# A hybrid attention and RWKV layer on eight cores: RMS inverse norms applied to the projections' results in place of x, and x and w_ada loaded in four turns

## The diff under test

x no longer gets its norm before the products. The slots multiply with AM*x alone (split in HH and HL), and two more columns, which hold the shift BM, give each slot's product with the shift (BIAS). A new VectorE step, `scaled`, multiplies a slot's result in PSUM by the inverse norms into SBUF and takes the bias off at halo columns that don't exist; the bias is added again in ScalarE's centre tap (times the sum of the taps) or copy. x and w_ada arrive interleaved in four turns, with the sum of squares carried along, and the norms are summed, inverted and spread between the last blocks of slots 0 and 1. Slots 0 and 1 take turns block by block to the end. The "norm" and "vt" jobs stand behind the next slot's products and no more at its k = 6. GpSimd makes the core's own h (HO) from HH + HL in four steps. A slot's PSUM banks are free after `scaled` and no more after both side taps. The gate's first row buffer is K0.

```diff
-        HH, HL = sb("HH", [P, KD, XW], F32R), sb("HL", [P, KD, XW], F32R)
+        XE = XW + 2
+        HH, HL = sb("HH", [P, KD, XE], F32R), sb("HL", [P, KD, XE], F32R)
...
-        MODS = SCRATCH[:, 0:HALF]
+        MODS = LEFT[:, in_left * D + XW + KD * 32:][:, 0:HALF]
+        SCALED = SCRATCH[:, :]
...
-                for k in range(KD):
-                    sp.dma_start(X[:, k, :], xt[k * P:(k + 1) * P, :]).then_inc(s_x[k], 16)
-                sp.dma_start(CST[:, 0:P], consts[:, 0:P]).then_inc(s_ident, 16)
                 for part in range(PARTS):
+                    for k in range(part * K_OF_PART, (part + 1) * K_OF_PART):
+                        sp.dma_start(X[:, k, :], xt[k * P:(k + 1) * P, :]).then_inc(s_x[k], 16)
                     for k in range(KD):
                         rows = w_ada[k * P:(k + 1) * P, 0:2 * D].rearrange("p (s h n) -> p s h n", s=2, h=PARTS)[:, :, part]
                         sp.dma_start(WA[part * KD + k].rearrange("p (s n) -> p s n", s=2), rows).then_inc(s_ada[part * KD + k], 16)
-                    for n in range(part * 2 // (PARTS // 2), min((part + 1) * 2 // (PARTS // 2), 2)):
-                        sp.dma_start(WR[:, n], w_slots[n]).then_inc(s_w[n], 16)
+                    if part == 0:
+                        sp.dma_start(CST[:, 0:P], consts[:, 0:P]).then_inc(s_ident, 16)
+                        for n in range(2):
+                            sp.dma_start(WR[:, n], w_slots[n]).then_inc(s_w[n], 16)
...
+                pool.wait_ge(d_hl, KD)
+                of_own = lambda a: a[:, :, XW - HALO:XW].bitcast(F32)
+                pool.tensor_tensor(HO, of_own(HH), of_own(HL), ALU.add).then_inc(g_ho, 1)
+                pool.wait_ge(g_ho, 1)
+                pool.wait_ge(a_rc, len(QUADS_SPREAD))
+                pool.tensor_tensor(HO, HO, RSTD[:, XW - HALO:XW].unsqueeze(1).broadcast_to((P, KD, HALO)), ALU.mult).then_inc(g_ho, 1)
+                pool.wait_ge(g_ho, 2)
+                pool.tensor_tensor(HO, HO, BM[:, :].unsqueeze(2).broadcast_to((P, KD, HALO)), ALU.add).then_inc(g_ho, 1)
+                pool.wait_ge(g_ho, 3)
+                ends, here = HO[:, :, 0:HALO:HALO - 1], prms("halo", 2 * (NP - 1), 2).unsqueeze(1).broadcast_to((P, KD, 2))
+                pool.tensor_tensor(ends, ends, here, ALU.mult).then_inc(g_ho, 1)
...
-                act.wait_ge(p_sq, 1)
-                act.activation(RS4, PS[:, 7, 0:QUAD], ACT.Sqrt, scale=1.0 / D, bias=prm("eps_norm")).then_inc(a_rs, 1)
-                act.wait_ge(p_rs, 1)
-                act.activation(by_quad(RSTD[:, :]), PS[:, 2:6, 0:QUAD], ACT.Copy).then_inc(a_rc, 1)
+                def norms_taken(turn):
+                    act.wait_ge(p_rs, turn + 1)
+                    for u, j in enumerate(QUADS_SPREAD[turn]):
+                        last = act.activation(RSTD[:, quad(j)], PS[:, 7 - u, 0:QUAD], ACT.Copy)
+                    last.then_inc(a_rc, 1)
...
-                def modulate(k):
-                    act.wait_ge(d_xn, k + 1)
-                    act.activation(X[:, k], X[:, k], ACT.Identity, scale=AM[:, k:k + 1], bias=BM[:, k:k + 1]).then_inc(a_h, 1)
-
                 def h_high(k):
-                    act.wait_ge(d_h, k + 1)
-                    act.activation(HH[:, k], X[:, k], ACT.Copy).then_inc(a_hh, 1)
+                    act.activation(HH[:, k, 0:XW], X[:, k], ACT.Copy, scale=AM[:, k:k + 1]).then_inc(a_hh, 1)
                 for part in range(PARTS):
+                    ks = slice(part * K_OF_PART, (part + 1) * K_OF_PART)
+                    for k in range(ks.start, ks.stop):
+                        squared(k)
                     modulations(part)
                     if part == 0:
                         high(0)
+                    if part == PARTS - 1:
+                        act.wait_ge(p_sq, 1)
+                        act.activation(RS4, PS[:, 6, 0:QUAD], ACT.Sqrt, scale=1.0 / D, bias=prm("eps_norm")).then_inc(a_rs, 1)
                     act.wait_ge(d_mod, part + 1)
-                    first, end = part * K_OF_PART, (part + 1) * K_OF_PART
-                    modulate(first + 1)
-                    for k in range(first, end, 2):
+                    act.activation(HH[:, ks, XW:XE], BM[:, ks].unsqueeze(2).broadcast_to((P, K_OF_PART, 2)), ACT.Copy)
+                    for k in range(ks.start, ks.stop):
                         h_high(k)
-                        if k + 3 < end:
-                            modulate(k + 3)
-                        h_high(k + 1)
-                        if k == 0:
-                            high(1)
-                act.activation(HO[:, :, :], X[:, :, XW - HALO:XW], ACT.Copy).then_inc(a_ho, 1)
+                    if part == 0:
+                        high(1)
+                for turn in range(len(QUADS_SPREAD)):
+                    norms_taken(turn)
+
+                chunks_of_slot = SCALED.rearrange("p (c n) -> p c n", n=HALO)[:, :, 1:CH + 1]
 
                 def centre(n, dst):
-                    act.wait_ge(p_mm, n + 1)
+                    act.wait_ge(d_y, n + 1)
                     act.wait_ge(d_hl, KD)
-                    act.wait_ge(a_ho, 1)
-                    b = slot_banks(n)
-                    act.activation(dst[:, 0:6 * CH].rearrange("p (a c n) -> p a c n", a=2, c=3),
-                                   PS[:, b:b + 2, 0:390].rearrange("p a (c n) -> p a c n", n=HALO)[:, :, :, 1:CH + 1], ACT.Copy, scale=prm("tap_c", n))
-                    act.activation(dst[:, 6 * CH:8 * CH].rearrange("p (c n) -> p c n", c=2),
-                                   PS[:, b + 2, 0:260].rearrange("p (c n) -> p c n", n=HALO)[:, :, 1:CH + 1], ACT.Copy, scale=prm("tap_c", n)).then_inc(a_cen, 1)
+                    act.activation(dst.rearrange("p (c n) -> p c n", n=CH), chunks_of_slot, ACT.Identity, scale=prm("tap_c", n), bias=BIAS[:, 1:2]).then_inc(a_cen, 1)
...
-                        act.wait_ge(p_mm, n + 1)
+                        act.wait_ge(d_y, n + 1)
+                        act.wait_ge(g_gate, KD)
                         dst = K0 if n == SHIFTED else VB[0][:, 0:T]
-                        b = slot_banks(n)
-                        act.activation(dst[:, 0:6 * CH].rearrange("p (a c n) -> p a c n", a=2, c=3),
-                                       PS[:, b:b + 2, 0:390].rearrange("p a (c n) -> p a c n", n=HALO)[:, :, :, 1:CH + 1], ACT.Copy)
-                        act.activation(dst[:, 6 * CH:8 * CH].rearrange("p (c n) -> p c n", c=2),
-                                       PS[:, b + 2, 0:260].rearrange("p (c n) -> p c n", n=HALO)[:, :, 1:CH + 1], ACT.Copy).then_inc(a_kv, 1)
+                        act.activation(dst.rearrange("p (c n) -> p c n", n=CH), chunks_of_slot, ACT.Identity, bias=BIAS[:, 0:1]).then_inc(a_kv, 1)
...
+                def square_added(k):
                     dve.wait_ge(a_sq, k + 1)
                     if k > 1:
                         dve.wait_ge(d_sq, k - 1)
                     dve.tensor_tensor(SUMSQ, SUMSQ, SQX[k % 2], ALU.add).then_inc(d_sq, 1)
...
                 def h_low(k):
                     dve.wait_ge(a_hh, k + 1)
-                    dve.tensor_tensor(HL[:, k], X[:, k], HH[:, k].bitcast(F32), ALU.subtract).then_inc(d_hl, 1)
-                x_normed(0, KD if PARTS == 2 else 2)
+                    dve.scalar_tensor_tensor(out=HL[:, k, 0:XW], in0=X[:, k], scalar=AM[:, k:k + 1], in1=HH[:, k, 0:XW].bitcast(F32), op0=ALU.mult, op1=ALU.subtract).then_inc(d_hl, 1)
                 for part in range(PARTS):
+                    ks = slice(part * K_OF_PART, (part + 1) * K_OF_PART)
+                    for k in range(max(ks.start, 1), ks.stop):
+                        square_added(k)
                     modulations(part)
-                    first, end = part * K_OF_PART, (part + 1) * K_OF_PART
-                    modulate(first)
-                    edges(first)
-                    for k in range(first + 1, end, 2):
-                        edges(k)
-                        if k + 1 < end:
-                            modulate(k + 1)
-                        h_low(k - 1)
-                        if k + 1 < end:
-                            edges(k + 1)
-                        h_low(k)
-                    if PARTS > 2:
-                        x_normed(end, end + K_OF_PART)
+                    dve.wait_ge(a_hh, ks.start + 1)
+                    dve.tensor_tensor(HL[:, ks, XW:XE], BM[:, ks].unsqueeze(2).broadcast_to((P, K_OF_PART, 2)), HH[:, ks, XW:XE].bitcast(F32), ALU.subtract)
+                    h_low(ks.start)
+                    if part == PARTS - 1:
+                        dve.wait_ge(a_rs, 1)
+                        dve.reciprocal(RS4, RS4).then_inc(d_rs, 1)
+                    h_low(ks.start + 1)
+
+                def scaled(n):
+                    dve.wait_ge(p_mm, n + 1)
+                    if n:
+                        dve.wait_ge(d_y, n)
+                        dve.wait_ge(d_conv, min(n, SHIFTED))
+                    b = slot_banks(n)
```

(126 more changed lines are left out.)

## The computation

```python
mod = einsum('bd,de->be', silu(c), w_ada) + b_ada
shift, scale, gate = split(mod, 3)
h = rms_norm(x, g_pre) * (1.0 + scale) + shift      # x (1, 1024, 1024)
proj = h @ w_in                                     # 23 column blocks ("slots") of 128 in use
q, k, v, g_att, rwkv_in, g_rwkv = split(proj)
rwkv_in = centered_shift(rwkv_in, shift_taps)       # taps[0]*x[t-1] + taps[1]*x[t] + taps[2]*x[t+1]
y_att = axial_gqa_attention(q, k, v)                # q, k normed per head, rotary
y_rwkv = bidir_rwkv7(rwkv_in)                       # two scans
m = concat([y_att * silu(g_att), y_rwkv * silu(g_rwkv)]) @ w_out
out = x + gate * rms_norm(m, g_post)
```

## Where the time went without the edit

| | us |
|---|---|
| median of 2 runs | 562.93 (561.17 to 564.68) |
| profiled execution | 564.85 |
| span of its slowest core (core 7) | 563.1 (cores 550.4 to 563.1) |
| busy: TensorE / VectorE / ScalarE / GpSimd | 473.2 / 351.3 / 218.3 / 218.8 |
| the slots' matmuls (L719), busy on HH / on HL | 105.1 / 56.8 |
| TensorE busy in 24 to 40, 40 to 60, 60 to 80 us | 13.46, 19.04, 17.91 |
| TensorE busy in each 20 us from 80 to 180 | 19.75 to 19.79 |
| TensorE busy in 200 to 220, 220 to 240 | 14.82, 8.33 |
| one high part of a slot's weights (L356), low part (L300) | 1.06, 2.49 |
| one h_high (L370, 1040 columns), reciprocal of 260 columns (L541) | 1.06, 1.78 |

### Profiler output for the unedited kernel

How to read it: one execution, slowest core, us unless ns; L and a number is a source line. 1 busy time by engine, 2 the same in 40 slices (tenths; PEclk the granted TensorE clock), 3 DMA queues, 4 the chain that set the end, 5 groups by cost and what they waited for, 6 DMA issues and landing times.

```text
span 563.1 us, 10565 instructions; the slowest of 8 cores (550.4 to 563.1 us)
## 1 busy us (share of the span) xinstructions
PE 473.2 (84%) x4314; PEld 381.0 (68%) x4314; DVE 351.3 (62%) x580; ACT 218.3 (39%) x472; POOL 218.8 (39%) x299
## 2 busy tenths in 40 slices
PE   0289999999999975579878997789898899999973
PEld 0146799999999964356546786668787778668851
DVE  2577563756648159676647588888889644274543
ACT  3445374333233215457313553455543312222211
POOL 0030048444444011000189605994598488600000
PEclk9989999999999999799769998898999999999995
DMA  8999512525341260512102321011103203003000
GB/s 222 289 297 281 188 39 74 159 84 178 97 148 79 80 225 15 168 28 51 36 0 76 103 66 29 1 30 31 29 1 142 85 3 113 2 1 115 2 1 38
DMA packets 23969, 50.80 MB, mean 90 GB/s; under 512 B 2032, under 2 KB 13808, under 8 KB 23920
## 3 DMA queue, kind: packets, MB, share of 16 engines
q1 hardware_dynamic: 23920, 50.12, 28.0%
HBM read 44.34 MB, written 5.77 MB: 89 GB/s over the span
## 4 chain that ended last, share of the span: by engine, by line
PE 33%; DVE 14%; POOL 7%; issue 3%; ACT 2%; DVEq 0%; POOLq 0%; ACTq 0%
PE PS L1651 6%; POOL XS L1183 3%; POOL TMP L1181 3%; PE PS L1249 3%; PE PS L1395 2%; PE PS L1660 2%; PE PS L1916 2%; DVE INV L1197 2%; PE PS L1638 2%; DVE MX L1312 2%; PE PS L1374 2%; PE PS L1122 2%; PE PS L1075 1%; PE PS L930 1%; DVE INV L1318 1%
## 5 line engine op out<-in xcount | busy, mean ns | idle before, releaser
L719 PE MATMUL PS<-HH,SPLIT 128*128 128x390 f32 x528 | 105.1, 329 | 2.3 <-ACT HH L370 1.2
L719 PEld LDWEIGHTS PS<-HH,SPLIT 128*128 128x128 f32 x528 | 86.1, 190 | 7.6 <-issue 7.4
L1183 POOL TENSOR_TENSOR XS<-XS,TMP 128x31 f32<-128x31 f32 (+15 forms) x124 | 73.8, 595 | 9.7
L1181 POOL TENSOR_TENSOR TMP<-NT,XS 128x31 f32<-128x31 f32 (+15 forms) x124 | 69.6, 561 | 9.7
L300 POOL TENSOR_TENSOR SPLIT<-WR,SPLIT 128x1024 fp32r<-128x1024 f32 x11 | 27.3, 2484 | 106.1 <-ACT SPLIT L356 106.1
L1577 DVE TENSOR_TENSOR PLACE<-PS,RH 128x512 f32<-128x512 f32 (+1 forms) x60 | 37.0, 632 | 40.7 <-PE PS L1651 40.6
L719 PE MATMUL PS<-HL,SPLIT 128*128 128x390 f32 (+1 forms) x264 | 56.8, 323 | 1.0 <-DVE HL L574 1.0
L598 DVE SCALAR_TENSOR_TENSOR X<-PS,PRM,X 128x128 f32<-128x128 f32 x72 | 19.4, 343 | 44.8 <-ACT X L394 44.8
L1651 PE MATMUL PS<-PLACE 128*128 128x128 f32 x288 | 44.2, 296 | 2.0 <-DVE PLACE L1577 2.0
L719 PEld LDWEIGHTS PS<-HL,SPLIT 128*128 128x128 f32 x264 | 43.3, 191 | 1.5 <-DVE HL L574 1.5
L609 DVE RECIPROCAL X<-X 128x1024 f32<-128x1024 f32 (+1 forms) x6 | 36.1, 6012 | 12.5 <-ACT X L404 12.4
(11 more groups left out here) (269 smaller groups left out, 1027.8 us busy)
## 6 DMA issues: line engine op xcount, KB each, us to landing
WR<-in_w_slots SPq DMA_DIRECT2D x19, 512.0 KB, 5.0
LEFT<-in_w_ada SPq DMA_DIRECT2D x24, 256.0 KB, 9.1
keys<-X SPq DMA_DIRECT2D x8, 576.0 KB, 3.5
KR<-keys SPq DMA_DIRECT2D x12, 384.0 KB, 3.6
X<-in_xt SPq DMA_DIRECT2D x8, 520.0 KB, 11.1
RSTD<-in_w_ada SPq DMA_DIRECT2D x4, 512.0 KB, 3.9
LEFT<-in_w_ada SPq DMA_DIRECT2D x4, 512.0 KB, 4.8
SA<-in_w_slots SPq DMA_DIRECT2D x8, 256.0 KB, 3.9
```

The costliest lines, as they stand in the source:

```text
L719: m = pe.matmul(PS[:, slot_banks(n) + b, 0:hi - lo], w[:, n % 2, k, :], h[:, k, lo:hi], start=(k == 0 and term == 0), stop=(k == KD - 1 an ...
L1181: link(pool.tensor_tensor(t, NT[:, j + 1:32, j].unsqueeze(2).broadcast_to((P, low, left)), XS[:, j, 0:left].unsqueeze(1).broadcast_to((P, ...
L1183: step = pool.tensor_tensor(XS[:, j + 1:32, 0:left], XS[:, j + 1:32, 0:left], t, ALU.add)
```

## Timing with the edit

New time over old: 1.092, so slower.

The changed kernel takes 616.21 us (median of 11 runs, 613.05 to 636.26) against 563.42 us before (median of 10); the ratio is 1.092, 95% interval 1.089 to 1.096. It is 52.8 us slower, where 559.9 us was forecast. The ratio is taken without those executions in which the cores of one die ran longer than the other's at a lower granted clock.

A forecast was written before the change was run, and what follows sets the result against it. The prediction took TensorE to bound the first stage, with transfers limiting its first two slots. From 562.9 us it took 8 off, added 4.5 and 0.5, and got 560, stated as 559.9 us, between 552.5 and 565.5.

The forecast's parts named there:

- later slots hold VectorE about 20 of 27 us a pair: Slots after the start: VectorE is busy about 20 of 27 us per two slots, so TensorE should stay full.
- TensorE no longer waits for x, but the transfers bound the first two slots: Start of first stage: the 23.98 us wait goes, last w_ada row lands near 51 us, third slot starts at 69; gain 8 us.
- where 66 was forecast: First stage: the second slot (slot 1) was put to end at 66 us, slot 0 at 64 us.
- split behind the spread of the norms as forecast: Before the third slot: its weights are split, 1.06 and 2.49 us, behind slot 0's end and the norms' spread: 69 us.
- TensorE waits once, behind the third slot, for the key squares of the slot before: After the third slot's products, near 81 us: TensorE waits for slot 1's key squares until about 85 us; 4 to 5 us lost.
- where about 85 was forecast: Behind the third slot: slot 1's key squares come after scaling, taps, tanh and copies, at about 85 us.
- The rival that the forecast named: First stage: the longer chain to squared keys stalls TensorE 2 us in eight slots, 575 us; slower by over 2% given 0.04.
- The end of the stage swallows the extra VectorE work: End of first stage: the key product's 6.11 us idle wait swallows most of the extra 2 us; 0.5 us added.

## Afterwards

### Why the prediction was wrong

The step that failed is the forecast that later slots hold VectorE about 20 of 27 us a pair, so that TensorE stays full. It priced the taps as before, 2.16 us a pass. The main cause: the change moved the side taps' input from PSUM to SBUF, so that VectorE's taps now have both inputs in SBUF, and such an operation waits while GpSimd's operation runs. Eight left taps that took 2.16 us beside GpSimd now take 7.12 us, and a pair of slots takes 34.25 us in place of 26.12. With the scaled result kept in PSUM (its banks are then free only after the side taps), and all else as in the change, the kernel takes 569.2 us, 47 us less than the change's 616.2 and 0.6% over the kernel before it. With GpSimd's multiplications and sums of seven gate rows cut to one column, and nothing else touched, it takes 586.9 us in one run.

The Trainium skill, "SBUF — State Buffer", section "SBUF: two separate sides", states that VectorE and GpSimd share a pair of SBUF ports as an exclusive lock, and that a VectorE operation with two SBUF inputs contends for it with a GpSimd operation that reads SBUF. By that rule, the traces agree: 2.16 us with one input in PSUM and 7.12 us with both in SBUF, beside the same GpSimd work.

Point by point:

- **TensorE no longer waits for x, but the transfers bound the first two slots; the third starts at 69 us, 8 us sooner.** The wait for x went, and the gain was 4.7 us: the third slot started at 72.14 us, against 76.83 before. The transfers bound only the start. TensorE last waited for one at 32.4 us, and from 39.4 to 69.5 us it was idle 1.7 us in all, for the parts of h. Its own work was the limit, so the second slot's products ended at 69.5 us where 66 was forecast. The weights of the third slot, split behind the spread of the norms as forecast, were ready at 71.95 us. The last operation of the first slot's scaling, on 16 columns, ended at 71.98 us, since it took 2.02 us beside GpSimd's split of the weights and not 0.24. That is the same collision, but it cost no time here, as TensorE needed those weights as well.
- **TensorE waits once, behind the third slot, for the key squares of the slot before, which stand behind ScalarE's tanh and copies; 4.5 us.** Right for this wait, but it was not the only one: the norms started at 90.74 us, after 5.62 us idle, where about 85 was forecast. The left and right taps of the first slot took 4.32 and 2.19 us instead of 2.16 each.
- **Later slots hold VectorE about 20 of 27 us a pair, so TensorE stays full.** This is the step that failed. VectorE was busy 27.03 us of a pair, which took 34.25 us. The forecast priced the taps as they had been, though their first input had changed from PSUM to SBUF. The 72 left taps took 47.5 us instead of 19.4. The unit keys (keys multiplied by their inverse norms) took 9.5 us instead of 5.1: their inputs were in SBUF before too, but they now fall beside GpSimd's work. With PSUM operands VectorE is busy 20.10 us of a 26.36 us pair: the forecast's 20 was the right number for another kernel. Besides, it weighed VectorE's busy share, and the length of the chain through all engines had no place in the sum.
- **Why the lost time came back in full.** Norms, square roots, the split of the next weights, centre tap, side taps, reciprocal, unit keys, next scaling, taps and squares follow each other, and the next norms wait for the squares. In one pair, 125.06 to 159.31 us, the left taps waited 4.9 us beyond their 2.2, the unit keys 1.7, the 16 columns 0.7: 7.3 us. Less these the chain is 27 us, hardly over TensorE's 26. So it had no slack to hide them in. With the gate rows cut, a pair takes 30.17 us and the same waits come to 3.2 us, which leaves 27 us again. And ScalarE hands GpSimd its weights right ahead of the centre tap, so GpSimd's three operations (6.7 us) start 1 us ahead of the left taps in the slots where it has them.
- **The jobs behind the next slot's products.** The rival that the forecast named (a longer chain stalls TensorE, 2 us in eight slots, 575 us) had the right symptom and too small a size, and not the cause: the chain was long by the waits beside GpSimd. The order alone, put into the kernel before, gives 564.6 us, ratio 0.998; with the jobs put back at k = 6 the changed kernel is slower still, 628.2 us in one run; and the added scaling step costs little when its result stays in PSUM.
- **The end of the stage swallows the extra VectorE work, 0.5 us.** That nearly held: from the key norms behind the last full slot (230.59 us on core 6, 193.29 on core 7 before) to the second stage it is 36.5 us, against 35.5 before.

What makes up the 52.8 us: the first stage ends 36 to 45 us later on every core. From the slowest core before (core 7) to the slowest core after (core 6), in the two profiled executions, the first stage is 38.3 us longer and the second 11.3. With the scaled result in PSUM the second stage starts at 227.8 to 232.1 us on the four cores looked at, 2.6 to 5.4 us later than on the same cores before; that kernel is still 4 to 6 us behind the kernel before. The other part is in the second stage, which the change didn't touch: core 6 took 345.6 us from there to its end, and 330.1 us before, at a lower granted clock. In the 40 us from about 43 us into that stage it was 0.63 against 0.96.

```profile
268.00:310.00 42.00, 37.18 (x167) 24.34 (x165) 26.23 (x48) 23.57 (x66) 0.12 (x1) 0.75 0.28 85
310.00:350.00 40.00, 31.64 (x125) 22.24 (x124) 22.50 (x29) 9.12 (x26) 25.59 (x44) 0.63 0.06 15
```

```profile
223.60:265.60 42.00, 36.35 (x196) 23.54 (x195) 28.86 (x52) 26.41 (x73) 0.04 (x1) 0.93 0.28 85
265.60:305.60 40.00, 29.74 (x188) 22.23 (x187) 25.77 (x31) 11.46 (x34) 29.98 (x50) 0.96 0.21 67
```

Those are the stretches of core 6, the changed kernel above, the kernel before below (TensorE, weight loads, VectorE, ScalarE, GpSimd, clock, DMA share, GB/s). With the scaled result in PSUM the whole of core 6 takes 563.9 us. So this part goes with the collision too. But in this execution cores 6 and 7 alone had the longer second stage (the other six took 330.4 to 334.3 us), and in other executions of the changed kernel other cores were the long ones, for example cores 4 and 5 with 609.9 and 611.2 us, where no other passed 602.6. How a first stage with a slow clock and waits of TensorE leads to this was not isolated and stays open.

### What to carry to other kernels

When a change moves an operand from PSUM to SBUF, price the operation anew: ask whether both inputs of a VectorE operation are now in SBUF, and what GpSimd does at that time. In a profile the sign is a mean far above the group's fastest, with the same instruction at its old price elsewhere (730 against 338 ns here). If the step is wanted, leave its result in PSUM; with the result left in PSUM the changed kernel took 569.2 us, with the result in SBUF 616.2. And weigh the length of the chain from one wait to the next, not the busy share of one engine: here a chain of about 27 us, without those waits, ran beside 26 us of TensorE work, so any wait in it showed.

### What the runs showed of the hardware

- A VectorE operation with both inputs in SBUF can be held by one GpSimd operation after another. The first three of the eight left taps from 130.98 us took 1.45, 1.98 and 2.53 us, one beside each of GpSimd's three, and the other five about 0.34 us. So a run of short operations loses nearly the whole of GpSimd's time (4.9 us of the 5.7 left to 136.64), and not one operation's.
- The wait goes the other way too. GpSimd's sum over 1024 columns took 3.24 us in place of 2.38 when it started, at 148.76 us, while the unit keys ran on VectorE (146.82 to 149.77 us) with both inputs in SBUF. With the scaled result in PSUM, GpSimd's split of the weights took 3.17 us in place of 2.42 where it started beside the unit keys.
- Reciprocals (one input) took 6.55 us with and without GpSimd beside them, and the scaling of 780 columns with one input in PSUM 0.95 us beside GpSimd and 0.96 without.
- TensorE's granted clock was 0.81 for most of 100 to 240 us in the changed kernel, even in stretches of 5 us where it was busy throughout; that is neither of its two levels, 1.2 and 2.4 GHz. A block of nine matmuls took 1.60 us there and 1.43 at 1.00. Behind the waits the mean clock of 5 us fell to 0.60. In the kernel before, from 100 to 180 us, it was 1.00 on all eight cores, with TensorE busy in 79.0 to 79.25 of the 80 us; in the changed kernel it was 0.79 to 0.80, with TensorE busy in 72.3 to 74.3. The Trainium skill, "TensorE: Matmul & The Clock Gate", section "Seeing it yourself", tells of a peak-current limit at 13/16 of the clock under dense matmul load on all cores. The 0.81 agrees with that figure; the kernel before, whose matmuls were denser, stood at 1.00 and so differs from it, and the measurement decides. What set the limit here was not isolated.
- In the first stage the slow clock cost little. TensorE waited in every pair for VectorE and ScalarE, and less the waits beside GpSimd a pair is 27 us both at a clock of 0.78 (34.25 less 7.3) and, with the gate rows cut, at 0.94 (30.17 less 3.2). With the scaled result in PSUM the clock was 1.00 again.
